# A hybrid attention and delta-rule block: the attention's PSUM banks divided as three for outputs and two for scores

**Profiler page.** The page is one execution under the profiler, slowest core; times in us unless marked ns, Lnnn a source line. Parts: engine busy times, 40 slices in busy tenths (PEclk is TensorE's granted clock), DMA queues, the critical chain, the costliest instruction groups (busy, mean ns, idle before and its releaser), DMA issues.

```text
span 2503.8 us, 57525 instructions; the slowest of 8 cores (2489.4 to 2503.8 us)
## 1 busy us (share of the span) xinstructions
PE 2210.8 (88%) x20340; PEld 1239.8 (50%) x20340; DVE 1271.6 (51%) x2657; ACT 1255.1 (50%) x2517; POOL 650.4 (26%) x1023
## 2 busy tenths in 40 slices
PE   3889678888978999999979996798889799999997
PEld 2544356666744444444445343566666344444443
DVE  3778667766556222211257885776665541122122
ACT  3778567777943111211157874787879221121111
POOL 1201136555530220011012112465555112201100
PEclk9999889899989999999989997999989899999998
DMA  5412000000037773346341110000000766624422
GB/s 122 125 18 34 2 2 11 7 7 11 7 81 235 126 114 89 110 76 107 113 133 43 27 26 2 7 7 11 7 7 11 220 150 116 104 101 93 76 59 84
DMA packets 65847, 167.80 MB, mean 67 GB/s; under 512 B 8992, under 2 KB 9120, under 8 KB 64800
## 3 DMA queue, kind: packets, MB, share of 16 engines
q0 software_dynamic: 40176, 77.85, 19.6%
q1 hardware_dynamic: 25392, 86.27, 10.2%
HBM read 208.37 MB, written 33.55 MB: 97 GB/s over the span
## 4 chain that ended last, share of the span: by engine, by line
PE 66%; DVE 15%; issue 7%; ACT 6%; DMA 3%; POOL 2%; DVEq 1%; SPq 1%; ACTq 0%; POOLq 0%
PE ps L434 63%; DVE s_gacc L448 5%; DMA s_oxt<-x 2%; ACT s_gacc L437 1%; DMA s_cbf<-cbf 1%; ACT s_gxbuf L437 1%; DVE s_tmpo L440 1%; DVE s_sm L440 1%; ACT s_gq L437 1%; ACT s_PT L437 1%; DVEq L59 1%; DVE s_gMD L440 1%; DVE s_QK L1108 1%; DVE s_gkbg L440 1%; DMA s_n_xt<-x 1%
## 5 line engine op out<-in xcount | busy, mean ns | idle before, releaser
L434 PE MATMUL ps<-s_hT,s_fwgu 128*128 128x512 bf16 x2816 | 612.4, 381 | 4.1 <-DVE s_hT L440 4.1
L437 ACT ACTIVATE s_PT<-ps 128x512 bf16<-128x512 f32 (+1 forms) x928 | 500.3, 589 | 132.4 <-PE ps L434 125.6
L434 PEld LDWEIGHTS ps<-s_hT,s_fwgu 128*128 128x128 bf16 x2816 | 276.4, 98 | 339.4 <-issue 9.9
L434 PE MATMUL ps<-s_QK 96*128 96x512 bf16 (+3 forms) x1088 | 349.1, 347 | 4.7 <-ACT s_PT L437 3.6
L437 ACT ACTIVATE s_fsgt<-ps 128x512 bf16<-128x512 f32 x176 | 105.2, 598 | 484.6 <-PE ps L434 484.6
L434 PE MATMUL ps<-s_Vtok,s_PT 128*128 128x65 bf16 x3296 | 249.3, 198 | 44.5 <-DVE s_QK L1108 17.6
L434 PEld LDWEIGHTS ps<-s_Vtok,s_PT 128*128 128x128 bf16 x3296 | 202.8, 101 | 140.6 <-issue 76.4
L1597 POOL DMA_DIRECT2D s_fwgu<-wg x88 | 47.0, 534 | 762.6 <-PE ps L434 758.3
L448 DVE SCALAR_TENSOR_TENSOR s_gacc<-s_gxbuf,s_convw,s_gacc 128x512 f32<-128x512 f32 x288 | 214.0, 750 | 44.1 <-ACT s_gacc L437 16.9
L434 PE MATMUL ps<-s_hT,s_pwb 128*128 128x512 bf16 x1024 | 234.7, 379 | 1.6 <-DMA s_pwb<-wfm 1.6
L440 DVE TENSOR_TENSOR s_factTb<-ps,s_fsgt 128x512 bf16<-128x512 f32 x112 | 77.5, 692 | 309.3 <-PE ps L434 309.3
(11 more groups left out here) (222 smaller groups left out, 3524.0 us busy)
## 6 DMA issues: line engine op xcount, KB each, us to landing
s_fwgu<-wg POOLq DMA_DIRECT2D x88, 256.0 KB, 5.0
s_fwgu<-wu POOLq DMA_DIRECT2D x88, 256.0 KB, 5.8
s_oxt<-x SPq DMA_DIRECT2D x32, 512.0 KB, 9.3
x2s<-s_ox2t SPq DMA_DIRECT2D x32, 512.0 KB, 6.2
s_fx2t<-x2s SPq DMA_DIRECT2D x32, 512.0 KB, 4.2
out<-s_fx3t SPq DMA_DIRECT2D x32, 512.0 KB, 2.9
s_pxt<-x SPq DMA_DIRECT2D x22, 512.0 KB, 4.8
s_fwd<-wd POOLq DMA_DIRECT2D x44, 256.0 KB, 6.9
```

Of the source, the lines that this page charges most:

```text
L434: return e.matmul(out, lhsT, rhs, start=start, stop=stop, skip_group_check=skip)
L437: return e.activation(out=out, in_=in_, func=func, **kw)
```

**Timings so far.**

| what | value |
|---|---|
| time, median of 3 runs | 2506.4 us |
| profiled execution: its time | 2505.66 us |
| profiled execution: span of the slowest core | 2503.8 us |
| spans of all cores | 2489.4 to 2503.8 us |
| mean granted TensorE clock | 0.951 to 0.953 of full speed |
| TensorE (PE) busy | 2210.8 us, 88% |
| VectorE (DVE) busy | 1271.6 us, 51% |
| ScalarE (ACT) busy | 1255.1 us, 50% |
| GpSimd (POOL) busy | 650.4 us, 26% |

**Task.**

```python
h = rmsnorm(x, norm1_g)
proj = h @ w_in                                  # one combined projection
# group A: 8 query heads in 2 key groups, three attention branches
s = einsum('btghd,bngd->bghtn', q, kc) * 64 ** -0.5      # compressed blocks
p = masked_softmax(s, valid);  o_cmp = p @ vc
imp = einsum('bghtn,ns->bgts', p, overlap)       # summed over the heads of a group
idx = top_k(where(forced, 1e9, imp), 8)          # 8 key blocks of 64 for each token
o_slc = softmax attention of q over the chosen key blocks
o_win = softmax attention of q over the last 512 tokens
o_nsa = rmsnorm(g0 * o_cmp + g1 * o_slc + g2 * o_win)
# group B: gated delta rule, 4 heads of 128, chunks of 64 tokens
o_gdn = rmsnorm(gated_delta_rule(...)) * silu(z)
x = x + concat([o_nsa, o_gdn]) @ w_out
x = x + (silu(h2 @ w_gate) * (h2 @ w_up)) @ w_down       # h2 = rmsnorm(x)
return rmsnorm(x, final_g)
```

**Modification.** The number of output banks goes from two to three and the score banks from three to two; the sum stays five. The schedule is worked out with three output banks in its first-in, first-out list, so a use of an output bank now waits for the third use before it, not the second. A score tile n now waits for the exponential of tile n - 2, not n - 3. The order of the steps, the distance between scores and values (LAG = 3), the five `PT` buffers and the three banks of the delta rule stay as they are.

```diff
@@ -83,7 +83,7 @@
-NOB = 2
+NOB = 3
 LAG = 3
 NPT = LAG + 2
 NSLOT = 11
@@ -943,8 +943,8 @@
-    STB = [0, 1, 2]
-    OUTB = [3, 4]
+    STB = [0, 1]
+    OUTB = [2, 3, 4]
     RECB = [5, 6, 7]
     NST, NREC = len(STB), len(RECB)
```

**After the run.** About level: a run takes 0.28% more time than it did.

The changed kernel takes 2514.0 us against 2506.4 us, medians of seven runs each. The ratio is 1.0028 with a 95% interval of [1.0015, 1.0042]: slower by about 7 us, little but clear of the noise.

What follows compares the result with a forecast made beforehand. The prediction took TensorE as the mixers' busiest engine, ordering the stage, with ScalarE close behind. 2506.4 - 25 + 35 = 2516 us, less a little for the clock, gave 2512 us, range 2478 to 2550 us.

Steps and rivals of the forecast that it cites:

- a loss of 35 us: Mixers, score matmuls: two score banks make them wait for late exponentials; 900 / 13 x 0.5 = 35 us lost.
- a gain of 25 us: Mixers: a third output bank removes TensorE's waits for VectorE to free one; 25 us gained of 38.2 us.
- a correction for the clock: Mixers, TensorE's granted clock 0.92: idle time may give some back, so the sum of 2516 us became 2512 us.
- the very burst that was read ahead of the run: Three exponentials from 504.21; the first ends near 504.75, so the score matmul of 504.06 would start 0.7 us late.
- one burst of half a microsecond in every 13 us: Mixers, roughly 450 us per sequence: about one burst of exponentials per 13 us, half a microsecond of it staying as loss.
- three rows that end when VectorE frees an output bank: TensorE's waits in the mixers, 15.7, 12.5 and 10.0 us, together 38.2 us over both sequences, claimed to lie on the path.
- a part comes back elsewhere: Mixers: part of the 38.2 us returns as TensorE's waits for operands that VectorE makes, leaving 25 us gained.

**Why the prediction came true, and where its steps missed.**

The main cause of the measured outcome: two effects of opposite sign nearly cancel. Taking the third score bank away, and nothing else, made the kernel 38 us slower (2544.1 us, ratio 1.0151 to the kernel before); giving the attention a third output bank on top of that brought, by the ratios, 31 us back (2514.0 us, ratio 1.0028). The forecast was a loss of 35 us and a gain of 25 us, a sum of 2516 us, and 4 us less by a correction for the clock, 2512 us; 2514.0 us was measured. So the two opposite mechanisms and their order of size were right, while a part of the closeness is luck: the loss was 3 us larger than counted and the gain 6 us larger, and the correction stood on a cause that the runs don't bear out.

**The loss.** The step was that with two score banks a score matmul has to wait for the exponential of the tile two before it, and that ScalarE, whose exponentials queue behind its copies for the delta rule, is late with that one. The wait is there, in the place and in the manner that was forecast. The timeline of the changed kernel shows the very burst that was read ahead of the run; TensorE first (start us, us, count, idle before):

```profile
503.86 0.28 PE L434 MATMUL ps<-s_Vtok,s_PT 128*128 128x65 bf16 x4
504.55 0.38 PE L434 MATMUL ps<-s_QK 96*128 96x512 bf16 x1 [0.41 <-ACT s_PT L437]
504.76 0.28 PE L434 MATMUL ps<-s_Vtok,s_PT 128*128 128x65 bf16 x4
```

and ScalarE beside it:

```profile
503.81 1.80 ACT L437 ACTIVATE s_PT<-ps 128x512 bf16<-128x512 f32 x3
505.51 0.60 ACT L437 ACTIVATE s_gXY<-ps 128x512 bf16<-128x512 f32 x1
```

Three exponentials run without a pause, the first ends near 503.81 + 1.80 / 3 = 504.41, and the score matmul that wants its bank starts at 504.55. The forecast took one burst of half a microsecond in every 13 us, a spacing that the three timeline rows it was read from don't show. The trace has 127 waits of 45.5 / 127 = 0.36 us, one in 884.6 / 127 = 7 us: twice as often, each smaller, so that two misses partly offset each other. Nor did this wait add itself to the time as it stands: with the score bank alone taken away it rose by 40 us, but all the listed waits of core 3 in the two mixer stages rose only from 151.0 to 164.9 us, since other waits shrank, and most of the rest of the loss stands in TensorE's busy time (below). The Trainium skill, "PSUM — Partial Sum Buffer", section "PSUM bank collisions raise a hardware error", has TensorE's writes and ScalarE's reads kept apart by whole bank (or by quadrant of partitions in it), not by address; so by that rule a new tile may not begin in the part of a bank that the exponential has already read. The trace agrees in that no score matmul starts before the exponential's end in the stretch above (504.55 after 504.41); the kernel's own semaphore sees to that, so no run here shows what would happen otherwise. With the exponentials cut to at most 128 columns the wait fell from 45.5 to 14.8 us, and the changed kernel, 7 us slower than the kernel before without the cut, was 16 us faster with it. That ties the loss to ScalarE's lateness; how large a part of the 38 us it is stays open, as it wasn't measured what the third output bank is worth with short exponentials.

**The gain.** The step took three rows that end when VectorE frees an output bank, 38.2 us, and counted 25 us. The worth of the third output bank is 31 us, so the term was sized too small. It missed a row: the wait for `QK` of line 1108, 18.2 us, which looks like scores waiting for their selection mask. The page's group of the values' matmuls shows whose idle time it was, in the kernel before and then in the changed one:

```profile
L434 PE MATMUL ps<-s_Vtok,s_PT 128*128 128x65 bf16 x3296 | 249.3, 198 | 44.5 <-DVE s_QK L1108 17.6
```

```profile
L434 PE MATMUL ps<-s_Vtok,s_PT 128*128 128x65 bf16 x3296 | 247.6, 197 | 0.9 <-ACT s_PT L437 0.9
```

Of the 44.5 us of idle time ahead of this group, 17.6 us ended with `QK` of line 1108. Matmuls of the values never read that mask; they waited because the mask had passed through the output bank that they wanted. Line 1108 is VectorE's copy of the mask out of that bank. The wait fell to 0.7 us. So did the like wait behind the transposes of the finished attention (`QK` of line 440, 6.4 us, gone). With both, the rows that a third bank could take away were 15.7 + 12.5 + 10.0 + 18.2 + 6.4 = 62.8 us. With the score bank alone removed the same rows stood at 13.6 + 12.6 + 2.0 + 18.6 + 6.2 = 53.0 us; that TensorE, held up by the scores, meets freer output banks would explain it, but was not tested. The third output bank then brought them down to 3.5 us. That a part comes back elsewhere was foreseen in kind: TensorE waits longer for the selection mask that VectorE makes, 26.0 us instead of 12.1, and for the delta rule's `gkdd`, 16.8 us instead of 10.5. The same rise, from 12.1 to 23.0 us, came when the third output bank was added with three score banks kept.

These rows do not add up to the gain by themselves. On core 3 the two mixer stages got 31.9 us shorter by the third output bank (916.5 to 884.6 us). All the listed waits in them fell by 17.9 us, from 164.9 to 147.0, and TensorE's busy time for the same matmuls by 13.5 us, from 744.6 to 731.1, at a higher granted clock. So a good part of the gain, 13.5 of 31.9 us, is not in listed waits at all, and the forecast had no term for it on this side.

**The correction by the clock.** The step took 4 us off the loss because idle time might give TensorE's clock back. The clock did rise in the changed kernel, but not for that reason and not on that side. One die's median span and granted clock, for the kernel before, the kernel with the score bank alone taken away, and the changed kernel:

```profile
die 0 (median of its cores): 2497.8 us, clock 0.952
```

```profile
die 0 (median of its cores): 2530.9 us, clock 0.953
```

```profile
die 0 (median of its cores): 2503.5 us, clock 0.959
```

With the score bank alone taken away there was more idle time (164.9 us of listed waits in the mixers of core 3, against 151.0), the clock stayed, and the loss was 38 us, more than the 35 of the estimate and not less. The clock rose with the third output bank, where the listed waits, 147.0 us, are no larger than before. It did so in each pair that differs in that bank: also from 0.932 to 0.940 with three score banks and two banks for the delta rule, and, together with the score bank moved, from 0.951 to 0.958 with the short exponentials. An estimate of its worth, if TensorE set the pace all the time, is (0.959 - 0.953) x 2503.5 = 15 us, near the 13.5 us of busy time above. No run holds the clock still, so whether it is a part of the gain or only goes with it, and why it rose, is open.

**Busy time that is waiting.** TensorE's listed waits in the two mixer stages of core 3 sum to 151.0 us in 148 waits before and to 147.0 us in 212 waits after, and yet the stages are 8.6 us longer; TensorE's busy time in them has risen from 720.1 to 731.1 us for the same matmuls. A part of this can be waiting that the records hide. In a steady row of matmuls of 128 columns each has a record of 0.22 us and the next starts 0.06 us later, as in these two of the kernel before:

```profile
503.37 0.22 PE L434 MATMUL ps<-s_QK 96*128 96x128 bf16 x1
503.43 0.22 PE L434 MATMUL ps<-s_cbf 128*128 128x128 bf16 x1
```

A stream so hides 0.16 us of each. Every time the stream breaks, that tail is seen once, and 64 more breaks times 0.16 us are 10 us. The Trainium skill, "TensorE: Matmul & The Clock Gate", section "Step-by-step: what each phase is for", says the same of the array: the drain of one matmul is covered by the fill of the next, and only an isolated one shows it. The 10 us are close to the 11 us here, but that is no proof: with the score bank alone taken away there were 217 waits, by the same reckoning 69 x 0.16 = 11 us, and the busy time rose by 24.4 us, to 744.6, at nearly the same clock (0.91). Stalls shorter than a tail would be listed nowhere and could make up the difference; no run isolates them. What is shown is that the listed waits understate what a lost bank costs: 13.9 us more of them stood in mixer stages that were 40.5 us longer.

**What to carry to other kernels.**

When banks, or any buffers, are moved from one ring to another, take the two halves apart, each with the freed buffer left idle if need be: a difference of 7 us was here a loss of 38 and a gain of 31, and so a place where something is to be won if the loss can be had smaller. Before adding up what one more buffer can save, ask of every wait row which instruction stood waiting and whether it reads what the named producer wrote; if it doesn't, the row is a wait for the buffer. Whether a ring of two is enough depends on how punctual its consumer is: here ScalarE was busy for about three quarters of the mixers (334.5 of 443.7 us in one of them), and still it was late 127 times. So look at what else that engine does between two tiles, not at its mean load alone. And compare the lengths of the stage, not only the listed waits, since busy time and clock move too.

**What the runs showed of the hardware that was not expected.**

An exponential of a quarter of the columns takes nearly half the time: in the kernel before with the exponentials cut short, on core 3, those of 128 columns took 276 ns and those of 512 columns 598 ns.

```profile
L437 ACT ACTIVATE s_PT<-ps 128x128 bf16<-128x128 f32 x848 | 228.4, 276 | 223.6 <-PE ps L434 207.2
L437 ACT ACTIVATE s_PT<-ps 128x512 bf16<-128x512 f32 x60 | 35.1, 598 | 33.9 <-PE ps L434 33.4
```

Taking over 200 us of work from ScalarE (its busy time went from 1255.1 to 1046.9 us, and from 1269.0 to 1047.2 us) moved the kernel before by 0.4% only, and the changed kernel by about 1.4%: the same relief was worth more where two score banks and not three stand between ScalarE and TensorE. TensorE's granted clock was higher with three output banks than with two in every pair of kernels, 0.959 against 0.953, 0.940 against 0.932 and, with a score bank less as well, 0.958 against 0.951 (medians of one die), without more listed waiting. The delta rule's third bank is worth more than any other here: without it the kernel takes 138 us more, and its granted clock in the mixers falls to 0.86:

```profile
288.50:796.00 507.50, 395.24 (x6250) 285.47 (x6247) 285.74 (x752) 340.28 (x672) 222.28 (x305) 0.86 0.04 6
1581.20:2090.60 509.40, 396.58 (x6251) 286.98 (x6246) 286.49 (x752) 341.41 (x672) 222.28 (x305) 0.86 0.04 6
```
